# Working on the norm by halves of the tokens, between the blocks of a three-layer kernel

## The chip, the core and the metric

The kernel runs on one core of a Trainium2 chip. The metric is the device time of one execution in microseconds (us); of the kernel before there are three runs, and one more execution that was profiled. TensorE is called PE here, VectorE DVE, ScalarE ACT, GpSimdE POOL, and SP is the engine that issues the weights' DMAs. PEld is PE's weight load.

## What is computed

512 tokens of width 1024 pass through a first block and two layers of a second block. Each part begins with an RMS norm, whose output feeds matmuls, and ends with a projection that is added to x:

```python
h = rms_norm(x, norm_mix)            # first block: mixer, then MLP
x = x + jnp.sum(gate * y, axis=2) @ w_out
h = rms_norm(x, norm_mlp)
x = x + jnp.square(jax.nn.relu(h @ w_up)) @ w_down
...
for l in range(DEPTH_2):             # second block: half FFN, mixer, half FFN
    mod = (c_act @ w_ada[l] + b_ada[l]).reshape(B, N_MOD, D_MODEL)
    h = modulate(rms_norm_2(x, norm_gain[l, 0]), mod[:, 0], mod[:, 1])
    x = x + 0.5 * mod[:, 2] * swiglu(h, ...)
    h = modulate(rms_norm_2(x, norm_gain[l, 1]), mod[:, 3], mod[:, 4])
    x = x + mod[:, 5] * hybrid_mixer(h, ...)
    h = modulate(rms_norm_2(x, norm_gain[l, 2]), mod[:, 6], mod[:, 7])
    x = x + 0.5 * mod[:, 8] * swiglu(h, ...)
```

So a norm of the whole x stands between every two parts: seven times besides the one at the start.

## The kernel before

**Tiling.** x lies in SBUF transposed: 8 chunks of 128 features on the partitions, 512 tokens on the free axis. The tokens are split into nothing smaller in the dense parts. Every dense product is done with a high and a low part of both operands (`h_hi`, `h_lo`, `w_hi`, `w_lo`), as three matmuls of 128x512 per chunk (lines 1035 to 1037, `mm3`). A *group* is one output tile: n chunks, 3n matmuls, accumulated in one PSUM bank. n is 8, or 6 in the last part of a feed-forward (`FFN_PARTS`).

**Order.** `plan` writes one list, `ORDER`, before anything is built, and each engine walks through it and takes its own share in that order. A step of the queue is two chunks of a group (`stretches`). `mm` picks the next bank of the group's ring and notes what must have been read from that bank before. `down_groups` makes the eight groups of a projection: each ends with the addition to x on DVE (L1704), a square on ACT (L1318) and an addition to `n_sum` on DVE (L1637 or L1640), by which the sum of squares for the next norm is built up chunk by chunk. The ring there is banks 4 and 5.

**The norm.** `norm_rest` follows the last of these groups. PE sums `n_sum` over the partitions (L1076, four small matmuls, eight records), ACT takes the root (L1210), DVE inverts it (L1646), PE spreads the inverse over the partitions (L1082), and for each chunk DVE scales x (L1417), ACT makes `h_hi` (L1218) and DVE `h_lo` (L1423). The *first groups* on the new h, three in front of a feed-forward or MLP and two in front of a mixer, are multiplied chunk by chunk as the chunks come, in step with each other. In front of a mixer these are query and key projections, each of which later needs a root of its own: square (L1230), sum on PE (L1090), root (L1238), two reciprocals (L1430) and `r` (L1445) on DVE. `late` puts these steps into the queue, one per step of two chunks, first come first served. `BARE_RING`, banks 5, 6 and 7, serves the projections there.

**Modulation.** `with_ada` strews the products c_act @ w_ada over the groups of a part: `ada_sum` is three DVE operations of 1024 columns on a tile that ACT's queue has loaded. The last one of a set is followed by `coefs` (L1576 to L1584), small operations on `mod`, `norm_a` and `res`. SiLU of c is kept in banks 6 and 7 (`cond`).

**Weights.** SP loads pieces of weights into eight slots (`NR`), POOL splits each into high and low (L1003, L1006), up to six ahead (`NH`). A slot is free once PE has used its piece (`w_used`).

## Time and profile before

| | us |
|---|---|
| median of 3 runs | 3692.1 (3690.52 to 3695.18) |
| the profiled execution | 3694.05 |
| its span | 3692.2 |
| PE busy | 3460.3 (94%) |
| PE weight loads | 2704.8 (73%) |
| POOL busy | 2375.1 (64%) |
| DVE busy | 1424.1 (39%) |
| ACT busy | 758.1 (21%) |
| mean granted clock of PE | 0.971 |

The span is the time from the first to the last instruction of the profiled execution. A matmul's row in a timeline is longer than its share of the time, since matmuls are pipelined: what one costs is read from the distance between two starts. The granted clock is a share of 2.4 GHz; it has two levels, 1.0 and 0.5. "[idle before]" names the idle time of an engine in front of a row and what ended it.

### The profile page before, as it was taken

To read this page: it belongs to the slowest core of one execution; us is meant where nothing else is said; L and a number is where in the kernel's file an instruction comes from. 1 tells how busy PE (TensorE), PEld (TensorE's weight loads), DVE (VectorE), ACT (ScalarE), POOL (GpSimd) and SP (SyncE) were. 2 spreads that over 40 slices of the span, in tenths; PEclk is the share of its full clock that TensorE was granted. 3 is DMA by queue.
4 is the path that set the end of the run, shared out by engine and by line. 5 is a ranking of instruction groups with operands and counts; after the bars stand their busy time and mean duration, and the time that the engine had idled before them with its cause. 6 is when DMAs were issued, how large, how long until landed. Compare 5 with 4: busy or idle time off the path is not lost.

```text
span 3692.2 us, 39941 instructions
## 1 busy us (share of the span) xinstructions
PE 3460.3 (94%) x15930; PEld 2704.8 (73%) x15930; DVE 1424.1 (39%) x2582; ACT 758.1 (21%) x1480; POOL 2375.1 (64%) x1238
## 2 busy tenths in 40 slices
PE   7876999999999998978999999999999889999999
PEld 6553666788878887756777888788876557787887
DVE  5755664243353224564433111232245654322111
ACT  2534332111121001243221100110012432211000
POOL 6413444877768776543668777777774436687775
PEclk9978999999999999999999999999999999999999
DMA  3212122354435443211233223254431112232222
GB/s 134 64 57 69 58 64 72 100 194 165 165 114 205 174 157 114 75 57 50 87 96 100 92 97 97 91 195 166 164 125 64 63 48 86 77 108 86 97 97 74
DMA packets 104185, 387.93 MB, mean 105 GB/s; under 512 B 11824, under 2 KB 12080, under 8 KB 97856
## 3 DMA queue, kind: packets, MB, share of 16 engines
q1 hardware_dynamic: 87984, 292.76, 24.1%
q10 hardware_dynamic: 16016, 92.62, 6.5%
q8 instruction: 127, 2.08, 0.2%
q14 instruction: 58, 0.48, 0.0%
HBM read 383.20 MB, written 2.13 MB: 104 GB/s over the span
## 4 chain that ended last, share of the span: by engine, by line
PE 86%; DVE 9%; ACT 3%; issue 2%; DMA 0%; ACTq 0%; DVEq 0%
PE psum L1035 27%; PE psum L1036 26%; PE psum L1037 26%; PE psum L1103 2%; PE psum L1145 2%; PE psum L1120 2%; DVE rs_t L1430 1%; PE psum L1090 1%; DVE s_sb L1470 1%; ACT s_sb L1256 1%; DVE s_sb L1507 1%; DVE neg_max L1475 1%; ACT sq_t L1230 0%; PE psum L1082 0%; DVE res L1584 0%
## 5 line engine op out<-in xcount | busy, mean ns | idle before, releaser
L1003 POOL TENSOR_TENSOR w_hi<-raw,ones 128x1024 fp32r<-128x1024 f32 (+3 forms) x591 | 1043.5, 1766 | 1142.5 <-PE psum L1037 1133.1
L1006 POOL TENSOR_TENSOR w_lo<-raw,w_hi 128x1024 fp32r<-128x1024 f32 (+3 forms) x591 | 1315.9, 2227 | 46.3
L1035 PE MATMUL psum<-h_hi,w_hi 128*128 128x512 f32 (+1 forms) x2744 | 1123.1, 409 | 52.2 <-DVE r L1445 25.5
L1036 PE MATMUL psum<-h_lo,w_hi 128*128 128x512 f32 (+1 forms) x2744 | 1084.8, 395 | 0.0
L1037 PE MATMUL psum<-h_hi,w_lo 128*128 128x512 f32 (+1 forms) x2744 | 1084.7, 395 | 0.0
L1035 PEld LDWEIGHTS psum<-h_hi,w_hi 128*128 128x128 f32 (+1 forms) x2744 | 523.3, 191 | 209.6 <-issue 47.3
L1037 PEld LDWEIGHTS psum<-h_hi,w_lo 128*128 128x128 f32 (+1 forms) x2744 | 522.8, 191 | 115.6
L1036 PEld LDWEIGHTS psum<-h_lo,w_hi 128*128 128x128 f32 (+1 forms) x2744 | 524.1, 191 | 106.9 <-issue 5.5
L1035 PE MATMUL psum<-a_hi,w_hi 128*128 128x512 f32 x960 | 375.3, 391 | 12.6 <-DVE x L1704 12.6
L1696 DVE TENSOR_TENSOR psum<-g_sb,psum 128x512 f32<-128x512 f32 x120 | 83.5, 696 | 785.6 <-PE psum L1037 699.2
L1036 PE MATMUL psum<-a_lo,w_hi 128*128 128x512 f32 x960 | 374.8, 390 | 0.0
L1037 PE MATMUL psum<-a_hi,w_lo 128*128 128x512 f32 x960 | 374.4, 390 | 0.0
L1378 ACT ACTIVATE g_sb<-psum 128x512 f32<-128x512 f32 x120 | 71.7, 598 | 942.1 <-PE psum L1037 855.5
L1256 ACT ACTIVATE s_sb<-s_sb,neg_max 128x128 f32<-128x128 f32 (+6 forms) x272 | 140.7, 518 | 517.2 <-DVE neg_max L1475 517.1
L1704 DVE SCALAR_TENSOR_TENSOR x<-psum,res,x 128x512 f32<-128x512 f32 x112 | 84.1, 751 | 371.2 <-PE psum L1037 371.1
L1430 DVE RECIPROCAL rs_t<-rs_t 128x256 f32<-128x256 f32 x110 | 187.7, 1732 | 84.0 <-ACT rs_t L1238 83.6
L1035 PEld LDWEIGHTS psum<-a_hi,w_hi 128*128 128x128 f32 x960 | 181.0, 189 | 51.6 <-DVE x L1704 13.9
L1037 PEld LDWEIGHTS psum<-a_hi,w_lo 128*128 128x128 f32 x960 | 181.0, 189 | 37.7
L1036 PEld LDWEIGHTS psum<-a_lo,w_hi 128*128 128x128 f32 x960 | 181.1, 189 | 37.5
L1470 DVE CUSTOM_DVE_ANT_0 s_sb<-psum,bias_t 128x128 f32<-128x128 f32 (+3 forms) x224 | 109.5, 489 | 180.6 <-PE psum L1103 133.6
L1385 ACT ACTIVATE a_hi<-psum 128x512 fp32r<-128x512 f32 x120 | 71.9, 599 | 492.9 <-DVE psum L1696 492.9
L1568 DVE CUSTOM_DVE_ANT_0 ada_t<-ada_t,psum 128x1024 f32<-128x1024 f32 x144 | 167.7, 1215 | 0.0
(189 smaller groups left out, 3256.0 us busy)
## 6 DMA issues: line engine op xcount, KB each, us to landing
raw<-weights_dram SPq DMA_DIRECT2D x489, 512.0 KB, 3.4
ada_t<-ada_dram ACTq DMA_DIRECT2D x48, 1536.0 KB, 7.1
raw<-weights_dram SPq DMA_DIRECT2D x72, 256.0 KB, 2.6
raw<-weights_dram SPq DMA_DIRECT2D x32, 384.0 KB, 3.0
bias_t<-biases_dram ACTq DMA_DIRECT2D x36, 256.0 KB, 2.8
bias_t<-cum_dram ACTq DMA_DIRECT2D x16, 256.0 KB, 3.7
out_dram<-x SPq DMA_DIRECT2D x8, 256.0 KB, 2.0
raw<-weights_dram SPq DMA_DIRECT2D x4, 408.0 KB, 3.1
```

The costliest lines, as they stand in the source:

```text
L1003: nc.gpsimd.tensor_tensor(high, piece, ones[:, 0:1].to_broadcast([P, n]), ALU.mult)\
L1006: nc.gpsimd.tensor_tensor(w_lo[:, p % NR, 0:n], piece, high.bitcast(F32), ALU.subtract)\
L1035: mm(dst, lh, rh, start=first, stop=False)
L1036: mm(dst, lh, rl, start=False, stop=False)
L1037: return mm(dst, ll, rh, start=False, stop=last)
L1103: ins = mm(bank(SCORE_BANKS[half], w), q, k, start=True, stop=u.kind != "att_c2")
L1256: ins = fn(to, s, ACT.Exp, bias=neg_max[:, r:r + 1], accum_out=row_sum[:, r:r + 1])
L1430: v.reciprocal(r, r).then_inc(sem["qk_inverse"], 1)
L1470: v.tensor_tensor_reduce(out=s[:, 0:w], in0=bank(SCORE_BANKS[half], w), in1=tile, scale=1.0, scalar=s[:, w:w + 1] if u.kind == "att_b" els ...
L1568: ins = v.tensor_tensor_reduce(out=part, in0=part, in1=c_bcast, scale=1.0, scalar=0.0, op0=ALU.mult, op1=ALU.add, accum_out=mod_raw[:, l, ...
L1696: v.tensor_tensor(bank(g.bank), g_sb[:, n % 2, :], bank(g.bank), ALU.mult)\
L1704: v.scalar_tensor_tensor(x[:, d, :], bank(g.bank), res_of(which, d), x[:, d, :], ALU.mult, ALU.add)\
```

## The change

At each of the seven places where a projection meets the next norm, the tokens are split into columns 0 to 255 and 256 to 511 for some of the groups:

- `close` takes the place of `down_groups` for the last projection of a part. Its first four groups are as before. The last four are multiplied for the first half of the tokens, one after the other, and then for the second half. Addition to x, square and sum follow by halves. Each of the four pieces of weights stays in its slot until its second pass. During the second pass, the sum, the root and the spread of the first half are in the queue (`norm_sum`, `norm_spread`), and after them the first half's chunks of h, one for every second step (`norm_chunks`).
- `norm_rest` multiplies the first groups for the first half, all eight chunks, and then for the second. In the first pass lie the second half's sum (behind chunk 1), its spread (behind chunk 3) and its chunks of h.
- There are three first groups everywhere, in banks 6, 7, 4 (`UP_FIRST`) or 6, 7, 5 (`MIX_FIRST`), and the other projections behind a mixer's norm use banks 0, 1, 3 (`MIX_RING`) in place of 5, 6, 7. The banks of the norm itself move accordingly.
- ACT may overwrite h as soon as the last group that read h is done (`H_USED`), and no longer only when every piece so far has been used.
- `with_ada` is applied to the up groups alone in a part that ends with `close`. `cond` is now done in both layers, because banks 6 and 7 are taken by first groups.
- The norm at the start stays whole (`WHOLE`).

```diff
+UP_FIRST = (6, 7, 4)
+MIX_FIRST, MIX_RING = (6, 7, 5), (0, 1, 3)
...
-def mm(g, c, end):
-
-    if c == 0:
...
-    put("mm", g, c, end, [READY.get((g.src, i)) for i in range(c, end)])
-    if end == g.n:
+    src = g.src if half < 0 else (g.src, half)
+    put("mm", g, c, end, [READY.get((src, i)) for i in range(c, end)], max(half, g.half))
+    if end == g.n and half != 0:
         if g.ends_piece:
             g.done = ("w_used", tick("w_used", len(g.pieces)))
         else:
             g.done = ("block_done", tick("block_done"))
+        if g.src == "h":
+            H_USED[0] = TOTAL.get("w_used", 0)
         g.after(g)
...
+        return self.sq[c % 2 if half < 0 else 0]
...
+def norm_sum(m, half):
+    n = tick("n_summed")
+    assert tick("n_rooted") == n and tick("n_inverse") == n
+    m.counts[half] = n
+    HELD[m.sq[0]] = ("n_rooted", n)
+    put("nsum", m, half)
...
+def norm_spread(m, half):
+    assert tick("n_spread") == m.counts[half]
+    m.before[half] = take(m.spread)
+    m.used = H_USED[0]
+    put("nspread", m, half)
...
+def norm_chunks(m, half):
+
+    norm_scale(m, 0, half)
+    norm_scale(m, 1, half)
+    norm_low(m, 0, half)
+    yield 0
+    for c in range(1, KC):
+        if c + 1 < KC:
+            norm_scale(m, c + 1, half)
+        norm_low(m, c, half)
+        yield c
...
+    if m.halves == WHOLE:
+        norm_sum(m, -1)
+        norm_spread(m, -1)
+        for c in norm_chunks(m, -1):
+            for g in firsts:
+                mm(g, c, c + 1)
+        return
+
+    second = norm_chunks(m, 1)
     for c in range(KC):
-        if c + 2 < KC:
-            scale(c + 2)
-            if c + 2 == KC - 1:
-                HELD[m.spread] = ("n_scaled", m.scales[KC - 1][0])
-        if c + 1 < KC:
-            put("nlow", m, c + 1)
         for g in firsts:
-            mm(g, c, c + 1)
+            mm(g, c, c + 1, 0)
+        next(m.first, None)
+        if c == 1:
+            norm_sum(m, 1)
+        if c == 3:
+            norm_spread(m, 1)
+        if c >= 4:
+            next(second)
+    for c in range(KC):
+        for g in firsts:
+            mm(g, c, c + 1, 1)
+        next(second, None)
...
+def close(keys, n, src, res, norm):
+
+
+    run_all(down_groups(keys[:4], n, src, res, norm))
+    pieces = {}
+
+    def half_group(d, half):
+        def held():
+            if half == 0:
+                pieces[d] = new_piece(keys[d], n * P)
+            return [pieces[d]]
+
+        def after(g):
+            g.index = tick("x_added")
+            HELD[g.bank] = READY[("x", d)] = ("x_added", g.index)
+            put("xadd", g, d, res)
+            if src == "a":
+                A_FREE[0] = g.done[1]
+            norm_square(norm, d, half)
+        return Group("down", n, src, DOWN_RING, P, held, after, -1, half == 1, half=half)
+
+    run_all([half_group(d, 0) for d in range(4, KC)])
+    norm.first = norm_chunks(norm, 0)
+    for at, _ in enumerate(stretches([half_group(d, 1) for d in range(4, KC)])):
+        if at == n // 2 - 2:
+            norm_sum(norm, 0)
+        elif at == n // 2:
+            norm_spread(norm, 0)
+        elif at > n // 2 and at % 2:
+            next(norm.first, None)
+    flush()
...
+            norm_rest(m, in_banks(groups[:3], UP_FIRST))
...
-        last = part == 3
-        nxt = new_norm((0, 0), *FFN_NORM) if last else None
-        jobs = groups + down_groups([("md", part, d) for d in range(KC)], KC, "a", "one", nxt)
+        keys = [("md", part, d) for d in range(KC)]
+        jobs = groups if part == 3 else groups + down_groups(keys, KC, "a", "one")
         run_all(with_ada(jobs, range(4 * part, 4 * part + 4), 16, ((0, 0), (1, 0))))
-    flush()
+    nxt = new_norm((0, 0), *FFN_NORM)
+    close(keys, KC, "a", "one", nxt)
     return nxt
...
+            norm_rest(m, in_banks(groups[:3], UP_FIRST))
             groups = groups[3:]
             if ada is not None:
-                if l == 1:
-                    cond()
+                cond()
                 ada_load()
                 ada_load()
-        jobs = groups + down_groups([("fd", l, n, part, d) for d in range(KC)], chunks, "a", (l, 2 * n),
-                                    nxt if part == 2 else None)
+        keys, closes = [("fd", l, n, part, d) for d in range(KC)], part == 2 and nxt
+        jobs = groups if closes else groups + down_groups(keys, chunks, "a", (l, 2 * n))
         if ada is not None:
             loads = (range(0, 6), range(6, 12), range(12, 16))[part]
             jobs = with_ada(jobs, [ada + i for i in loads], ada + 16, ((l, 1), (l, 2)))
         run_all(jobs)
         at += chunks
+        if closes:
+            close(keys, chunks, "a", (l, 2 * n), nxt)
     flush()
...
+    q = [normed((l, "qa", i), "query", (l, 0), ("r0", i), MIX_RING) for i in range(4)]
+    k = [normed((l, "ka", i), "key", (l, 1), ("r0", 4 + i), MIX_RING) for i in range(4)]
     order = [q[0], k[0], q[1], k[1], q[2], k[2], q[3], k[3]]
-    norm_rest(mix, order[:2])
-    run_all(order[2:] + token_groups((l, "va"), S, "v0"))
+    norm_rest(mix, in_banks(order[:3], MIX_FIRST))
+    run_all(order[3:] + token_groups((l, "va"), S, "v0", MIX_RING))
     flush()
...
                             tok = slice(g.block * P, (g.block + 1) * P)
                             ins = mm3(bank(g.bank, g.width), hi[:, c, tok], lo[:, c, tok], wh, wl, first, last)
                         else:
-                            ins = mm3(psum[0:g.width, g.bank * S:(g.bank + 1) * S], wh, wl, hi[:, c, :], lo[:, c, :],
-                                      first, last)
+                            ins = mm3(bank(g.bank)[0:g.width, cs], wh, wl, hi[:, c, cs], lo[:, c, cs], first, last)
+                    if half == 0 and g.half < 0:
+                        continue
```

How the queue changes. First, PE's instructions at the last boundary (output projection of the second layer's mixer, `m_hi` and `m_lo`, and then the feed-forward's norm). Before:

```order
L1037 MATMUL psum<-m_hi,w_lo 128x512
L1076 MATMUL psum<-ones,n_sum 128x1 [waits row_max,n_added]
L1076 MATMUL psum<-ones,n_sum 128x1 x3
L1082 MATMUL psum<-cst,n_inv 128x128 [waits n_inverse]
L1082 MATMUL psum<-cst,n_inv 128x128 x3
L1035 MATMUL psum<-h_hi,w_hi 128x512 [waits w_lo,h_lo]
L1036 MATMUL psum<-h_lo,w_hi 128x512
```

Now (lines 1138 to 1140 stand for 1035 to 1037, 1181 for 1076, 1189 for 1082), at the first half's sum, three steps into the second pass of `close`:

```order
L1139 MATMUL psum<-m_lo,w_hi 128x256
L1140 MATMUL psum<-m_hi,w_lo 128x256
L1181 MATMUL psum<-ones,n_sum 128x1 [waits n_added]
L1181 MATMUL psum<-ones,n_sum 128x1
L1138 MATMUL psum<-m_hi,w_hi 128x256
```

and its spread, two steps on, with what surrounds it:

```order
L1138 MATMUL psum<-m_hi,w_hi 128x256 [waits x_added]
L1139 MATMUL psum<-m_lo,w_hi 128x256
L1140 MATMUL psum<-m_hi,w_lo 128x256
L1138 MATMUL psum<-m_hi,w_hi 128x256
L1139 MATMUL psum<-m_lo,w_hi 128x256
L1140 MATMUL psum<-m_hi,w_lo 128x256
L1189 MATMUL psum<-cst,n_inv 128x128 [waits n_inverse,row_max]
L1189 MATMUL psum<-cst,n_inv 128x128
L1138 MATMUL psum<-m_hi,w_hi 128x256
```

The sum and the spread stood one behind the other between the last group of the projection and the first one on h; now 12 matmuls of the other half stand between them, and more behind. Second, DVE's instructions at the end of the first feed-forward of a layer, where the last modulation sum (`ada_t`) and `coefs` (`mod`, `norm_a`, `res`) are. Before, between additions to x (L1704):

```order
L1568 ISA ada_t,mod_raw<-ada_t,psum 128x1024
L1568 ISA mod_raw 128x1
L1568 ISA ada_t,mod_raw<-ada_t,psum 128x1024
L1568 ISA mod_raw 128x1
L1576 TENSOR_TENSOR mod<-mod_raw,lay 128x24
L1580 SCALAR_TENSOR_TENSOR norm_a<-mod,lay 128x8
L1584 TENSOR_SCALAR res<-mod 128x8
L1576 TENSOR_TENSOR mod<-mod_raw,lay 128x24
L1580 SCALAR_TENSOR_TENSOR norm_a<-mod,lay 128x8
L1584 TENSOR_SCALAR res<-mod 128x8
L1704 SCALAR_TENSOR_TENSOR x<-psum,res,x 128x512
```

Now, between products of the up groups (L1811 and L1814, before L1696 and L1699):

```order
L1682 ISA mod_raw 128x1
L1690 TENSOR_TENSOR mod<-mod_raw,lay 128x24
L1694 SCALAR_TENSOR_TENSOR norm_a<-mod,lay 128x8
L1698 TENSOR_SCALAR res<-mod 128x8
L1690 TENSOR_TENSOR mod<-mod_raw,lay 128x24
L1694 SCALAR_TENSOR_TENSOR norm_a<-mod,lay 128x8
L1698 TENSOR_SCALAR res<-mod 128x8
L1811 TENSOR_TENSOR psum<-g_sb,psum 128x512
L1814 TENSOR_TENSOR a_lo<-psum,a_hi 128x512
L1811 TENSOR_TENSOR psum<-g_sb,psum 128x512
L1814 TENSOR_TENSOR a_lo<-psum,a_hi 128x512
L1820 SCALAR_TENSOR_TENSOR x<-psum,res,x 128x512
```

The block is the same; it stood between two of the projection's additions to x, and stands now ahead of the last two products of the part.

## Rows read from the trace of the kernel before

**Rows 1.** The page, parts 1 and 2: PE's busy time, granted clock.

```profile
PE 3460.3 (94%) x15930; PEld 2704.8 (73%) x15930; DVE 1424.1 (39%) x2582; ACT 758.1 (21%) x1480; POOL 2375.1 (64%) x1238
...
PEclk9978999999999999999999999999999999999999
```

**Rows 2.** PE's waits: in total, times, longest (us).

```profile
PE psum L1076 <- DVE n_sum L1640: 15.8, 7, 2.3
PE psum L1035 <- DVE h_lo L1423: 14.1, 6, 2.4
...
PE psum L1035 <- DVE x L1704: 12.6, 3, 6.1
```

**Rows 3.** Timeline of PE, last boundary: start, us, operation, [idle before].

```profile
3319.88 0.39 PE L1037 MATMUL psum<-m_hi,w_lo 128*128 128x512 f32 x1
3322.53 1.05 PE L1076 MATMUL psum<-ones,n_sum 128*128 128x1 f32 x8 [2.26 <-DVE n_sum L1640]
...
3327.77 0.79 PE L1035 MATMUL psum<-h_hi,w_hi 128*128 128x512 f32 x1 [2.36 <-DVE h_lo L1423]
3328.36 0.63 PE L1036 MATMUL psum<-h_lo,w_hi 128*128 128x512 f32 x1
3328.78 0.63 PE L1037 MATMUL psum<-h_hi,w_lo 128*128 128x512 f32 x1
...
3346.15 0.39 PE L1035 MATMUL psum<-h_hi,w_hi 128*128 128x512 f32 x1
```

**Rows 4.** Timeline of all engines in the same boundary, rows of DVE and ACT.

```profile
3320.31 0.75 DVE L1704 SCALAR_TENSOR_TENSOR x<-psum,res,x 128x512 f32<-128x512 f32 x1 [3.27 <-PE psum L1037]
...
3321.15 0.60 ACT L1318 ACTIVATE psum<-x 128x512 f32<-128x512 f32 x1 [4.84 <-DVE x L1704]
3321.77 1.28 ACT L1210 ACT_TABLE_LOAD   x1
3321.78 0.69 DVE L1640 TENSOR_TENSOR n_sum<-psum,n_sum 128x512 f32<-128x512 f32 x1 [0.73 <-ACT psum L1318]
```

**Rows 5.** Stretches: length, busy us (count) by engine, PEclk, DMA.

```profile
726.00:746.00 20.00, 14.82 (x57) 11.86 (x56) 12.99 (x19) 7.63 (x11) 4.77 (x3) 0.74 0.08 26
...
3319.00:3339.00 20.00, 14.81 (x63) 11.78 (x62) 12.99 (x19) 8.91 (x12) 4.53 (x3) 0.83 0.08 27
```

**Rows 6.** Timeline of PE at the first boundary into a mixer.

```profile
1464.14 0.39 PE L1037 MATMUL psum<-a_hi,w_lo 128*128 128x512 f32 x1
...
1486.49 0.39 PE L1035 MATMUL psum<-h_hi,w_hi 128*128 128x512 f32 x1
```

**Rows 7.** The page, part 5: weight loads (busy us, mean ns).

```profile
L1035 PEld LDWEIGHTS psum<-h_hi,w_hi 128*128 128x128 f32 (+1 forms) x2744 | 523.3, 191 | 209.6 <-issue 47.3
```

**Rows 8.** Timeline of PE: matmuls with 408 columns.

```profile
239.03 0.35 PE L1037 MATMUL psum<-w_hi,h_lo 128*128 128x408 f32 x1
...
239.59 0.35 PE L1037 MATMUL psum<-w_hi,h_lo 128*128 128x408 f32 x1
```

**Rows 9.** Groups of DVE, shapes kept apart: one operation at two widths.

```profile
L1470 DVE CUSTOM_DVE_ANT_0 s_sb<-psum,bias_t 128x512 f32<-128x512 f32 x56 | 38.5, 688 | 31.3 <-PE psum L1103 26.1 <-PE psum L1107 4.3
...
L1470 DVE CUSTOM_DVE_ANT_0 s_sb<-psum,bias_t 128x256 f32<-128x256 f32 x56 | 23.6, 422 | 27.1 <-PE psum L1107 17.0 <-PE psum L1103 9.2
```

**Rows 10.** Timelines of DVE and PE at the end of that feed-forward, first layer.

```profile
1442.28 1.21 DVE L1568 CUSTOM_DVE_ANT_0 ada_t<-ada_t,psum 128x1024 f32<-128x1024 f32 x1
...
1453.56 0.75 DVE L1704 SCALAR_TENSOR_TENSOR x<-psum,res,x 128x512 f32<-128x512 f32 x1
...
1447.92 0.39 PE L1037 MATMUL psum<-a_hi,w_lo 128*128 128x512 f32 x1
...
1454.36 0.79 PE L1035 MATMUL psum<-a_hi,w_hi 128*128 128x512 f32 x1 [6.05 <-DVE x L1704]
```

**Rows 11.** Timelines of PE and DVE: a root's sum and its last operation.

```profile
1487.86 1.02 PE L1090 MATMUL psum<-sq_t,cst 128*128 128x512 f32 x2
...
1493.04 0.75 DVE L1445 SCALAR_TENSOR_TENSOR r<-psum,lay,rs_t 128x512 f32<-128x512 f32 x1
```

208 lines of the change are left out of this document (112 added, 96 removed).

## The prediction

> **What bounds the kernel now.** I read the page first, then TensorE's waits, then the timelines around them. PE is busy for 94% of the span, and its granted clock is at or near full in most slices [rows 1]; the chain of waits, the page's fourth part, runs through it as well. So the kernel lasts as long as PE's queue of matmuls, and a change can gain in three ways only: fewer or shorter matmuls, fewer waits of PE, or less time at the lower of the two clock levels. The list of PE's waits shows where the blocks meet: 15.8 us in 7 waits for the sum of squares, 14.1 us in 6 for the first `h_lo`, and 12.6 us in 3 for `x`, the longest of them 6.1 us [rows 2].
>
> One boundary in detail, the last of seven. The last matmul of the down projection starts at 3319.88 and the first one on the new h at 3327.77 [rows 3]. Between them DVE, ACT, DVE and PE hand one chunk to each other: add to x, square, add to the sum (0.75, 0.60, 0.69 us), and the square root needs a table load of 1.28 us that ends after the sum is there [rows 4]. After the gap, matmuls follow each other by 0.43 us (3328.36 to 3328.78), twice the usual distance [rows 3]: the granted clock was 1.2 GHz for a part of the stretch, which the mean of 0.83 over 20 us shows (0.17 x 20 us x 2 = 6.8 us at half) [rows 5]. The clock fell after PE had been idle for most of 7.6 us.
>
> **Part 1: the seven boundaries, a gain.** At full clock one 128x512 matmul costs 0.2267 us (the spacing in the timeline). From the start at 3319.88 to the start at 3346.15 there are 73 of them, the last one of the down projection and the 72 of the three first groups: 26.27 - 73 x 0.2267 = **9.7 us** lost, idle time and half clock together [rows 3]. The other four with FFN banks give 11.1 (the first, whose mean clock is lower, 0.74 [rows 5]), 9.8, 9.7 and 9.7, worked out in the same way. The two boundaries into a mixer have two first groups: 1464.14 to 1486.49 is 22.35, less 49 x 0.2267 = **11.2 us** [rows 6], and 11.2 at the other one. Sum: 11.1 + 9.8 + 3 x 9.7 + 2 x 11.2 = 72.4 us. The change can take all of this away if, at each step, the half that is worked on by DVE and ACT is covered by matmuls of the other half; then the clock has no reason to fall either.
>
> **Part 2: halved matmuls, a cost.** Per boundary the four last chunks (n x 3 matmuls each, n = 8 four times and 6 three times) and the first groups (72) are issued twice with 256 columns. 4 x (96 + 72) + 3 x (72 + 72) = 1104 matmuls become 2208. The trace has no 256-column matmul of this type, so its spacing is bounded. From below: half of 0.2267, 0.113, a cost of nothing. From above: each half still has a full weight load, whose record lasts 0.191 us [rows 7]; if it were the pace, 2 x 0.191 - 0.227 = 0.155 us more for each. Between the two: the 408-column matmuls of the same type follow each other by 0.187 us (239.03 to 239.59 in three steps) [rows 8], so they are already faster than the weight load's record, and a line through 408 and 512 columns (0.038 us for each 100) gives 0.129 at 256. Taking only the columns off at that of the full clock (256 / 2.4 GHz) gives 0.120. I take 0.124, the middle: 2 x 0.124 - 0.2267 = 0.021, times 1104 = **23.5 us**. That a full weight load can be repeated in less than 0.124 is shown by the sums of squares: eight matmuls of one column, each with its own 128-column load, lie in 1.05 us with the last one's own 0.25 [rows 3], so 0.114 apart.
>
> The Trainium skill, page "TensorE: Matmul & The Clock Gate", section on LDWEIGHTS, gives a weight load columns / 1.2, 107 ns for 128 columns; this agrees with the 0.114 of the rows, and by it the load hides behind a 256-column matmul. The same page's "Back-to-back issue gap" speaks against the change: 81 ns at 128 columns and 131 ns at 512 make, interpolated, an estimate of 98 at 256, so that a half would cost three quarters of a whole. The rows here contradict its 512-column figure (0.2267), and its ratio would put 408 columns at 0.20 where the row has 0.187.
>
> **Part 3: the norm's own matmuls, a cost.** The eight records of the sum and the eight of the spread stood in the idle time. Now they lie in PE's busy queue: 16 x 0.114 = 1.8 us, seven times = **12.6 us**.
>
> **Part 4: the small waits that are left.** On DVE, a full chunk's add, square, add takes 3320.31 to 3322.47 = 2.16 us, in which DVE stands still during ACT's square [rows 4]. A half-width operation is shorter by 0.27 us (0.688 against 0.422 for 512 and 256 columns [rows 9]), so the three take 1.4 us; one chunk's scale and low part, of the kind and length of that addition (0.75), come to 2 x 0.48, with the small overlap of starts 0.9. With n = 8 a half group lasts 24 x 0.124 = 3.0 us, and DVE has 1.4 + 2 x 0.9 = 3.2 for it: just about even. With n = 6 it lasts 2.2 us, and DVE has 1.4 + 1.5 x 0.9 = 2.75: it falls behind by half a us in each of three groups. Following both queues step by step, PE waits some 0.2 us at the first sum (the chain of 1.8 us against two steps of 0.74), 1.2 at the second sum (or, in front of a mixer, at the third first group, whose bank 5 waits for the last `x`) and 0.7 at the second spread: 2 us for n = 6, 0.1 for n = 8. 3 x 2.0 + 4 x 0.1 = **6.5 us**. Nothing is queued behind these waits but PE's own matmuls; POOL's splits run up to 6 pieces ahead, and while the four chunks are held for two passes it can still prepare two of the first three groups, and the third in 4.3 us of the 6.6 that three half groups last. So POOL and SP get no new wait that reaches PE.
>
> **Part 5: the modulation sums leave the down projection, a gain.** The last sum with its two sets of coefficients holds DVE from 1442.28 to 1453.56, so that PE, which has only banks 4 and 5 there, stands still from 1447.92 to 1454.36, and then runs at half clock [rows 10]. From 1447.92 to 1464.14 there are 36 matmuls: 16.22 - 8.16 = 8.1 us lost, and 7.9 in the other layer: **16.0 us**. The third wait for `x` in [rows 2] is worth 12.6 - 2 x 6.1 = 0.4. In the changed kernel the same 11.3 us lie behind the ninth of twelve up groups, where the ring has four banks and a group lasts 5.4 us: the delayed product is 2.9 us late at most and is needed two groups later. In the MLP there are only eight groups: the block comes ahead of the products of chunks 6 and 7, which the first down group reads 4 and 5 us after it starts. With a block of 8.5 to 11.3 us that is a wait between 0 and 2.5 us, and I take **1.2 us**.
>
> **Part 6: the mixer's banks, a cost.** Three roots are now due at once, and the queue hands out one part of a root per step of two chunks. The fourth root's sum is issued two steps before a group wants its bank 0. From the start of a root sum to `r` is 1487.86 to 1493.79 = 5.9 us [rows 11], two steps and the sum itself are 3.6: a wait of 2.4 us, where before there were three steps and another sum between. Twice: **4.8 us**. The extra SiLU in the first layer lies on ACT, which has time.
>
> **Sum:** 72.4 + 16.0 + 0.4 - 23.5 - 12.6 - 6.5 - 1.2 - 4.8 = 40.2 us. The profiled execution lasted 3694.05 (its span 3692.2, 1.9 around it), 2 us above the median of 3692.1. 3692.1 - 40.2 = 3651.9, and I say **3652**.
>
> **Rivals.**
> - *The weight load becomes the pace* (slower). Place: all 2208 half matmuls. Price by the load's record: 0.155 x 1104 = 171 instead of 23.5, so 3652 + 148 = 3800. It decides from the point where the gain of 40.2 + 23.5 = 63.7 is used up: 63.7 / 1104 = 0.058 above 0.227 for the pair, a spacing of 0.142. For it: no 256-column row, and the 191 ns. Against it: 408 columns at 0.187 and one column at 0.114. If a half costs three quarters of a whole, 0.170, it is 0.113 x 1104 = 125 and 3753. The skill's gap figures are this last case. Together 9%.
> - *Waits remain and the clock still falls.* If DVE's order costs PE 2 us or more at each boundary, the half-clock part comes back: 9.7 less 7.6 idle = 2.1, seven times = 15 us: 3667. For it: DVE is even or over at n = 6. Against it: PE's idle time is at most a quarter of before in one piece. 12%.
> - *The coefficient stall moves instead of vanishing.* A product late by 11 us stops the up groups, 16 us come back: 3668. Against it: four banks. 6%.
> - *Everything goes better*: spacing 0.113 and no waits, 3652 - 23.5 - 6.5 = 3622. 3%.
>
> **How the numbers follow.** The forecast has 70%, and its own range is that of the spacing (0.113 to 0.135) and the waits (2 to 20 us): 3630 to 3678. That takes in the second and third rival; what is left out is the first one and the last, and some error of the forecast's own. About 0.2%, 7.4 us, is what a measurement of this kernel can tell from no change. Slower by more than that: 9%, the first rival. Within it: 4%, if the spacing is near 0.142. Faster: 87%.
>
> **What would show it.** In the profile of the changed kernel: 256-column rows spaced 0.12 to 0.13 us (right) or 0.17 and more (wrong, part 2); PE's wait list without the 15.8 and 14.1 us, with waits for `n_sum`, `x` or `n_inv` under 2 us; a granted clock of 1.00 in stretches laid over the boundaries; no 6.1 us wait for `x`; about 2.4 us for `r` in each mixer of the second block. It is wrong if 256-column matmuls have a fixed part that neither 408 nor 512 columns show, or if DVE's small operations take longer next to a busy POOL, which in the old boundaries was mostly idle.

## The result, and the profile after

The changed kernel takes **3639.2 us** (3637.1 to 3640.9) beside 3692.1 us before: a ratio of 0.985, 95% interval 0.984 to 0.987. It is faster by 52.9 us where 40 were forecast. Measured again beside the experiments it came out 48.7 and 50.0 us below the kernel before (3641.9 and 3640.9 us, ratios 0.986 both times).

The page of after, parts 1 and 2, against [rows 1]: 1104 more matmuls in about the same busy time.

```profile
PE 3447.4 (95%) x17034; PEld 2746.0 (76%) x17034; DVE 1442.9 (40%) x2757; ACT 777.5 (21%) x1572; POOL 2373.3 (65%) x1238
...
PEclk9988999999999999989999999999999999999999
```

PE's waits in after (us in total, times, longest), against [rows 2]. The 15.8 us for `n_sum` are 1.2, and the 14.1 us for `h_lo` are the 2.4 of the norm at the start. The 12.6 us for `x` are gone; the 2.6 that stand there now are two new waits of 1.3 us, at the third first group in front of each mixer. New are 0.6 us at a spread (L1189) too, and the waits for `r` have grown from 25.5 us in 4 to 29.9 in 6. The waits for `sq_t`, the square that a root is summed from, have shrunk from 41.5 us in 35 to 37.8 in 30.

```profile
PE psum L1138 <- DVE r L1559: 29.9, 6, 7.1
...
PE psum L1138 <- DVE x L1820: 2.6, 2, 1.3
PE psum L1138 <- DVE h_lo L1537: 2.4, 1, 2.4
...
PE psum L1181 <- DVE n_sum L1755: 1.2, 2, 0.8
...
PE psum L1189 <- DVE psum L1530: 0.6, 1, 0.6
```

The last boundary again, timeline of PE in after (start, us, operation), against [rows 3]:

```profile
3261.31 0.50 PE L1181 MATMUL psum<-ones,n_sum 128*128 128x1 f32 x4
3261.67 0.36 PE L1138 MATMUL psum<-m_hi,w_hi 128*128 128x256 f32 x1
...
3262.11 0.28 PE L1138 MATMUL psum<-m_hi,w_hi 128*128 128x256 f32 x1
3262.23 0.28 PE L1139 MATMUL psum<-m_lo,w_hi 128*128 128x256 f32 x1
...
3263.19 0.60 PE L1189 MATMUL psum<-cst,n_inv 128*128 128x128 f32 x4
3263.55 0.36 PE L1138 MATMUL psum<-m_hi,w_hi 128*128 128x256 f32 x1
```

Halves follow each other by 0.120 us (3262.11, 3262.23). The sum of the first half (four records at 3261.31) and its spread (3263.19) stand between matmuls of the second half, and no row has an idle time ahead of it. Two stretches of 20 us laid over boundaries (between the feed-forwards, and the last), after (length, busy us and count of PE, PEld, DVE, ACT, POOL, then PEclk and DMA), against 0.74 and 0.83 in [rows 5]:

```profile
2329.00:2349.00 20.00, 19.92 (x139) 18.51 (x139) 8.22 (x16) 5.03 (x10) 12.12 (x7) 1.00 0.24 83
3246.00:3266.00 20.00, 20.00 (x162) 19.69 (x162) 7.44 (x17) 4.96 (x10) 8.32 (x5) 1.00 0.15 53
```

PE is busy for all or nearly all of them, and the granted clock is 1.00. The stretches over the other five boundaries read the same.

What is new and costs something is in the second block's mixers. Timeline of PE in after, the first of the two:

```profile
1481.41 0.50 PE L1138 MATMUL psum<-h_hi,w_hi 128*128 128x512 f32 x1 [2.21 <-DVE r L1559]
...
1483.11 1.91 PE L1197 MATMUL psum<-sq_t,cst 128*128 128x512 f32 x2
...
1485.24 0.63 PE L1139 MATMUL psum<-h_lo,w_hi 128*128 128x512 f32 x1
1485.67 0.59 PE L1140 MATMUL psum<-h_hi,w_lo 128*128 128x512 f32 x1
```

PE waits 2.21 us for `r`. A little later the matmuls are spaced 0.43 us (1485.24 to 1485.67), the lower clock level of 1.2 GHz, for 3.4 us in all.

**One table for all runs.** Each stretch lies between two marks that every kernel has: from the first matmul of the fourth group of a closing projection, which is whole everywhere, to the first matmul of the fourth group on the new h. Each number is the difference of two starts in the timeline (us; n is the chunks of a closing group; B1 to B7 are the boundaries in order, B3 and B6 those into a mixer, where in the kernel before the coefficient stall lies too; "mixers" is the sum of both stretches from there to the fourth group of the mixer's output projection; "start" is from the first matmul on an h to B1). The third execution of after and the second of five banks, which are left out, repeat B1 to B7 within 0.01.

```
                 B1     B2     B3     B4     B5     B6     B7   mixers  start
n                 8      8      6      8      6      6      8
before         54.62  54.17  57.94  53.23  46.43  57.73  53.24   997.0  679.2
before again   53.34  54.13  57.65  53.23  46.46  57.71  53.23   996.9  676.9
sums moved     54.62  54.52  48.40  53.23  46.44  48.38  53.24   995.2  679.7
cut in place   56.56  56.86  58.20  55.36  49.47  58.11  55.36   999.5  679.0
firsts whole   54.96  54.59  52.07  55.83  50.98  51.97  55.87  1000.6  676.8
close whole    54.83  55.67  47.93  53.91  47.90  47.85  55.63  1005.5  682.4
after          47.50  47.50  42.96  47.50  42.68  42.68  47.50  1005.6  673.2
after again    47.50  47.50  42.95  47.50  42.67  42.68  47.50  1005.5  682.7
five banks     47.50  47.50  42.96  47.50  42.68  42.69  47.50   996.7  680.3
later sum      47.50  47.50  42.58  47.50  42.18  42.31  47.50   993.5  679.9
both small     47.45  47.32  42.39  47.33  42.39  42.39  47.45   996.5  681.1
quarters       82.21  82.21  70.13  82.22  70.14  70.14  82.22  1003.4  673.6
```

Without waits the boundary's stretch is the same to 0.01 us in every execution; with idle time and a falling clock in it, it isn't (B1: 54.62 and 53.34).

In B3 and B6 the marks don't enclose quite the same work. Before has two first groups there, so the sums of two roots lie inside the stretch: one at 1487.86 [rows 11], the other at 1492.84, and the 24 matmuls of the third group, from 1486.49 [rows 6] to 1493.85, take 7.36 us in place of 24 x 0.2267 = 5.44. In after, where B3 ends at 1459.09, these two sums lie behind it (1460.48 and 1465.46). Timeline of PE in after, the first of them:

```profile
1460.48 1.02 PE L1197 MATMUL psum<-sq_t,cst 128*128 128x512 f32 x2
```

So 1.9 us of B3 and as much of B6 in before, before again, sums moved and cut in place belong to "mixers" in the other rows. From before to after B1 to B7 give 59.0 us as they stand and the mixers take back 8.5; for the same work it is 55.2 and 4.7. Either way it is **50.5 us**, in the middle of the three measurements (52.9, 48.7, 50.0).

### The profile page after: what moved, and what is told of

The parts are those of the page before. It is cut to its first block, busy times and chain, and to the rows that moved or that the text cites. A ratio compares the mean times of both kernels' runs of the same rounds, so it can differ in the third digit from the quotient of the medians.

```text
span 3635.8 us, 42471 instructions
## 1 busy us (share of the span) xinstructions
PE 3447.4 (95%) x17034; PEld 2746.0 (76%) x17034; DVE 1442.9 (40%) x2757; ACT 777.5 (21%) x1572; POOL 2373.3 (65%) x1238
## 3 DMA queue, kind: packets, MB, share of 16 engines
q8 instruction: 136, 2.23, 0.2%
HBM read 383.20 MB, written 2.13 MB: 106 GB/s over the span
## 4 chain that ended last, share of the span: by engine, by line
PE 86%; DVE 8%; ACT 3%; issue 2%; DMA 0%; ACTq 0%; DVEq 0%
PE psum L1138 27%; PE psum L1139 26%; PE psum L1140 26%; PE psum L1211 2%; PE psum L1253 2%; PE psum L1228 2%; DVE rs_t L1544 2%; DVE s_sb L1584 1%; PE psum L1197 1%; ACT s_sb L1366 1%; DVE neg_max L1589 1%; DVE s_sb L1621 1%; ACT sq_t L1340 0%; DMA small<-first_small_dram 0%; ACT L1348 0%
## 5 line engine op out<-in xcount | busy, mean ns | idle before, releaser
L1138 PE MATMUL psum<-h_hi,w_hi 128*128 128x512 f32 (+2 forms) x2912 | 1148.5, 394 | 42.7 <-DVE r L1559 29.9
L1139 PE MATMUL psum<-h_lo,w_hi 128*128 128x512 f32 (+2 forms) x2912 | 1108.9, 381 | 0.0
L1140 PE MATMUL psum<-h_hi,w_lo 128*128 128x512 f32 (+2 forms) x2912 | 1108.7, 381 | 0.0
L1138 PEld LDWEIGHTS psum<-h_hi,w_hi 128*128 128x128 f32 (+1 forms) x2912 | 552.5, 190 | 191.0 <-issue 41.9
L1140 PEld LDWEIGHTS psum<-h_hi,w_lo 128*128 128x128 f32 (+1 forms) x2912 | 552.1, 190 | 107.6
L1139 PEld LDWEIGHTS psum<-h_lo,w_hi 128*128 128x128 f32 (+1 forms) x2912 | 553.5, 190 | 99.4 <-issue 6.3
L1138 PE MATMUL psum<-a_hi,w_hi 128*128 128x512 f32 (+1 forms) x1064 | 392.5, 369 | 0.0
L1139 PE MATMUL psum<-a_lo,w_hi 128*128 128x512 f32 (+1 forms) x1064 | 391.8, 368 | 0.0
L1140 PE MATMUL psum<-a_hi,w_lo 128*128 128x512 f32 (+1 forms) x1064 | 391.8, 368 | 0.0
L1811 DVE TENSOR_TENSOR psum<-g_sb,psum 128x512 f32<-128x512 f32 x120 | 83.5, 696 | 734.3 <-PE psum L1140 641.4
L1820 DVE SCALAR_TENSOR_TENSOR x<-psum,res,x 128x512 f32<-128x512 f32 (+1 forms) x132 | 88.4, 670 | 357.5 <-PE psum L1140 357.5
```

The lines of the kernel that those rows point to most:

```text
L1138: mm(dst, lh, rh, start=first, stop=False)
L1139: mm(dst, lh, rl, start=False, stop=False)
L1140: return mm(dst, ll, rh, start=False, stop=last)
L1811: v.tensor_tensor(bank(g.bank), g_sb[:, n % 2, :], bank(g.bank), ALU.mult)\
L1820: v.scalar_tensor_tensor(x[:, d, cs], bank(g.bank)[:, cs], res_of(which, d), x[:, d, cs], ALU.mult, ALU.add).then_inc(sem["x_added"], 1)
```

## The experiments

**1. Is the difference at the start caused by the change?** The profiled executions of before and after already differ by about 6 us ahead of the first changed instruction. Both kernels were profiled again, unchanged.

> The kernel before, unchanged, profiled once more. It is to tell what two executions of the same code differ by. The aligned traces of before and after differ by 5.9 us already ahead of the first changed instruction (the attention stage of the first block, 136 to 210 us), where the code of both is the same. If that is a difference between executions, this one has a median ratio of 1.000 and that stage comes out 2 us or more away from the first profile of before. If it is caused by the change (through the weights' queue, say), this profile has the stage within 0.5 us of the first one's.

> The changed kernel, unchanged, beside the other three. Ratio to before 0.9853 as measured first (interval 0.984 to 0.9866), 3638 to 3640 us. Its second profile tells how much of the difference in the attention stage is there again: by the theory that it is a difference between executions, the 5.9 us ahead of the first changed instruction come out as another number, apart by 2 us or more; by the rival they come out as 5.4 to 6.4 once more.

Measured: 3693.8 us, ratio 1.0005 (0.9996 to 1.0014), and 3641.9, 0.986 (0.985 to 0.988). The 6.0 us of the first pair (679.2 and 673.2) are 5.8 the other way in the second (676.9 and 682.7), and two executions of the same after differ by 9.5 us there. The granted clock differs with it: stretches of the same 85 us, in before, before again, after and after again, one row each:

```profile
130.00:215.00 85.00, 70.04 (x300) 49.48 (x301) 58.68 (x114) 45.72 (x85) 29.40 (x20) 0.90 0.16 49
```

```profile
130.00:215.00 85.00, 69.70 (x318) 48.55 (x318) 60.54 (x119) 47.45 (x88) 29.40 (x20) 0.96 0.16 49
```

```profile
130.00:215.00 85.00, 69.76 (x322) 48.64 (x321) 60.25 (x120) 49.84 (x90) 29.39 (x20) 0.98 0.15 49
```

```profile
130.00:215.00 85.00, 69.57 (x308) 48.13 (x310) 60.47 (x114) 47.22 (x88) 29.14 (x20) 0.94 0.16 49
```

0.90, 0.96, 0.98 and 0.94 for the same code. From 0 to 680 us it is 0.94, 0.94, 0.95 and 0.93; the shortest start has the highest clock and the longest the lowest. Why the clock differs between executions isn't shown. So what is compared from here on is the table, from B1 on, and medians only beside it. The rival (a cause in the change) is out.

**2. The modulation sums alone.** Kernel before, with

```diff
-        jobs = groups + down_groups(..., nxt if part == 2 else None)
+        downs = down_groups(..., nxt if part == 2 else None)
+        closes = part == 2 and nxt
+        jobs = groups if closes else groups + downs
...
+        if closes:
+            run_all(downs)
```

and the same in the MLP.

> The kernel before, with one part of the change alone: in the last part of the MLP and of each layer's first feed-forward the modulation sums and their coefficients are strewn over the up groups and none over the down groups. Theory (the stall of PE on x behind the coefficients vanishes, because the up groups have four banks and are late by 3 us at most): 16.0 + 0.5 us less, so 3675.5 from 3692. Rival (the 11 us of DVE stop the up groups in place of the down groups, and the stall only moves): 3690 to 3692, with a new wait of PE for a product or a_lo of several us.

Measured: 3673.4 us beside 3690.5, ratio 0.995 (0.994 to 0.997), 17.1 us less. In the table B3 and B6 lose 9.5 and 9.4 us, and no wait for `x` or for a product is left in PE's list. The stall vanishes: up to the last matmul of the projection B3 loses 8.1 us, as forecast. The other 1.5 lie in the boundary itself. From that last matmul to the first one on h are 8.74 us before and 8.14 here, and what follows takes 0.9 less, at a mean granted clock of 0.91 in place of 0.87. Why the clock fell for less time there isn't shown. B2 got nothing from the moved sums (54.17 and 54.52), and the mixers are 1.8 us shorter. From B1 on the trace has 20.3 us less, the medians 17.1.

The block is also shorter in its new place. Timelines of DVE and of POOL in this run, from the last part of the last modulation sum through the coefficients:

```profile
1405.48 1.21 DVE L1574 CUSTOM_DVE_ANT_0 ada_t<-ada_t,psum 128x1024 f32<-128x1024 f32 x1
...
1409.01 1.41 DVE L1582 TENSOR_TENSOR mod<-mod_raw,lay 128x24 f32<-128x24 f32 x1
...
1410.66 1.70 DVE L1590 TENSOR_SCALAR res<-mod 128x8 f32<-128x8 f32 x1
1412.40 0.18 DVE L1582 TENSOR_TENSOR mod<-mod_raw,lay 128x24 f32<-128x24 f32 x1
...
1412.82 0.17 DVE L1590 TENSOR_SCALAR res<-mod 128x8 f32<-128x8 f32 x1
```

```profile
1410.47 1.87 POOL L1012 TENSOR_TENSOR w_lo<-raw,w_hi 128x768 fp32r<-128x768 f32 x1
1414.36 1.47 POOL L1009 TENSOR_TENSOR w_hi<-raw,ones 128x768 fp32r<-128x768 f32 x1 [2.02 <-PE psum L1043]
```

and in the kernel before, rows of DVE and then of POOL in the same microseconds:

```profile
1446.99 2.23 DVE L1584 TENSOR_SCALAR res<-mod 128x8 f32<-128x8 f32 x1
1449.26 1.83 DVE L1576 TENSOR_TENSOR mod<-mod_raw,lay 128x24 f32<-128x24 f32 x1
...
1451.32 2.20 DVE L1584 TENSOR_SCALAR res<-mod 128x8 f32<-128x8 f32 x1
...
1446.80 2.40 POOL L1006 TENSOR_TENSOR w_lo<-raw,w_hi 128x1024 fp32r<-128x1024 f32 x1
1449.16 1.89 POOL L1003 TENSOR_TENSOR w_hi<-raw,ones 128x1024 fp32r<-128x1024 f32 x1
1451.13 2.37 POOL L1006 TENSOR_TENSOR w_lo<-raw,w_hi 128x1024 fp32r<-128x1024 f32 x1
```

The operation of 8 columns takes 2.23 us and ends at 1449.22, when POOL's split from 1446.80 ends (1449.20); the next one ends at 1451.09, POOL's at 1451.05; the third at 1453.52, POOL's at 1453.50. In the run with the sums moved POOL pauses from 1412.34 to 1414.36, and the same operations take 0.18 and 0.17 us there (1412.40 and 1412.82). So the long durations are waits for a POOL operation under way. The Trainium skill says so too, page "SBUF — State Buffer", section "SBUF: two separate sides": DVE and GpSimd share a pair of ports, whoever starts first holds it for its whole instruction, and of DVE's operations this concerns those in a two-port mode or with two inputs in SBUF. The trace agrees on the wait (the ends lie within 0.05 us of each other). It doesn't touch every operation: the additions to x, with one input in PSUM, take 0.74 to 0.75 us in before, both for the 20 that start with a POOL operation under way and for the 132 that don't, and those of half width in after take 0.47 to 0.49 either way (28 and 28). So the block is 11.3 us long in [rows 10], where POOL works without a gap, and 7.5 here (1405.48 to 1412.99), where POOL waits between splits; in after it is 7.5 too.

**3. Cutting alone.** Kernel before in its own order, matmuls of the same groups as two of 256 columns back to back:

```diff
+    parts = [slice(0, S // 2), slice(S // 2, S)] if g in SPLIT_UP else [slice(0, S)]
+    for k, q in enumerate(parts):
+        ins = mm3(bank(g.bank)[0:g.width, q], wh, wl, hi[:, c, q], lo[:, c, q],
+                  first and k == 0, last and k == len(parts) - 1)
```

> The kernel before in its own order, but every 128x512 matmul of the last four groups of a closing projection and of the first groups behind each norm (but the one at the start) is issued as two of 256 columns, three and three per chunk. 600 + 456 = 1056 pairs. It costs what splitting alone costs. Theory (spacing of 0.120 as in the profile of after, so 0.0133 us for a pair at full clock and nothing at half clock): 12 to 14 us more, 3705. By the prediction's 0.124 for a half: 22 us more, 3714. Rival (a half costs 0.142 or more when the weight loads of both halves fall due in a row): 61 us more or above, 3753 and up.

Measured: 3706.3 us beside 3690.5, 15.8 more, ratio 1.0045 (1.0032 to 1.0057). The table has 2.12 and 2.13 us in B4 and B7, where 168 pairs at 0.0133 make 2.24. The other boundaries scatter around their share, from 0.3 in B3 to 3.0 in B5. The table's sum is 12.6 for B1 to B7, and the mixers have 2.5 more, for which I have no cause. Timeline of PE, first groups of the last boundary:

```profile
3345.05 0.41 PE L1040 MATMUL psum<-h_lo,w_hi 128*128 128x256 f32 x1
3345.27 0.41 PE L1041 MATMUL psum<-h_hi,w_lo 128*128 128x256 f32 x1
...
3346.86 0.28 PE L1041 MATMUL psum<-h_hi,w_lo 128*128 128x256 f32 x1
3346.98 0.28 PE L1039 MATMUL psum<-h_hi,w_hi 128*128 128x256 f32 x1
```

At half clock the halves stand 0.213 apart (3345.05 to 3345.27), half of 0.427: there cutting costs nothing. At full clock it is 0.120. The forecast's 0.124 is too high and the slower rival is out.

**4. Where does the weight load become the pace?** After, each half matmul as two of 128 columns.

```diff
+    parts = [cs] if half < 0 else [slice(cs.start, cs.start + P), slice(cs.start + P, cs.stop)]
```

> The changed kernel, with every matmul of the halved groups issued as two of 128 columns: 4416 in place of 2208. It finds where the weight load becomes the pace, which was the prediction's slower rival. Theory (a 128-column load can be repeated every 0.112 us, as the norm's own one-column matmuls show, and a 256-column matmul at 0.120 stands just above that): spacing 0.112, so 4416 x 0.112 - 2208 x 0.120 = 230 us more, 3869. Rival (loads never show, a matmul costs columns / 2.4 GHz and 13.3 ns): spacing 0.067, 29 us more, 3668.

Measured: 3858.7 us, 217 more than after's 3641.9 (ratio to before 1.046, 1.044 to 1.047). Timeline of PE:

```profile
3440.03 0.28 PE L1140 MATMUL psum<-m_hi,w_lo 128*128 128x128 f32 x1
3440.14 0.28 PE L1138 MATMUL psum<-m_hi,w_hi 128*128 128x128 f32 x1
3440.25 0.28 PE L1139 MATMUL psum<-m_lo,w_hi 128*128 128x128 f32 x1
```

0.112 us apart, as the load's theory says; B1 gives (82.21 - 5.44 - 1.74) / 672 = 0.1117 (5.44 is the whole fourth group and 1.74 the norm's own matmuls, see part 3 below). One column costs the same (0.114 [rows 3]), so it isn't the columns that set it. The 230 of the forecast left out that the 7.2 us of waits at n = 6 vanish under the longer matmuls, and rounded 0.1117 up: 4416 x 0.1117 - 2208 x 0.120 - 7.2 = 221, which is the sum of the table's B columns. So 256 columns at 0.120 stand only 0.008 above the pace of the load. The forecast's bound from the one-column matmuls, 0.114 [rows 3], was the right row for it; the 0.191 of the load's own record was the wrong one: in this run, too, it lasts 0.19 while the next one starts 0.11 later.

**5. Each part of the idea alone.** After, with the first groups whole:

```diff
-    second = norm_chunks(m, 1)
-    for c in range(KC): ...
+    for _ in m.first:
+        pass
+    norm_sum(m, 1)
+    norm_spread(m, 1)
+    for c in norm_chunks(m, 1):
+        for g in firsts:
+            mm(g, c, c + 1)
```

> The changed kernel with the second half of the idea taken out: the last four chunks of a closing projection are still multiplied by halves, but the three first groups are multiplied whole, behind the sum, spread and chunks of both halves. Theory (without matmuls of the other half beside it, the second half's chain from its last addition to its first h_lo is idle time of PE again, about 6.3 us with operations of half width, and the clock falls and costs another 2.1): 8.4 less 1.0 for matmuls not split and 0.9 for sums in idle time = 6.6 us at each of seven places, so 3639 + 46 = 3685. Rival (the halved projection alone is enough, what is left of the chain is under 3 us and the clock holds): 3650 to 3660.

and with the closing projection whole:

```diff
-    run_all(down_groups(keys[:4], n, src, res, norm))
+    run_all(down_groups(keys, n, src, res, norm))
+    norm.first = norm_chunks(norm, 0)
+    norm_sum(norm, 0)
+    norm_spread(norm, 0)
+    next(norm.first)
```

> The other part alone: all eight groups of a closing projection are multiplied whole, in two banks, and only the norm's sum, spread and chunks and the three first groups go by halves (the second half's spread stands behind chunk 6, since bank 1 is read until then). Theory (the first half's chain starts only after the last whole chunk, so PE is idle for 7.0 us and the clock falls, 2.1 more, while 1.2 for matmuls not split and 0.9 for sums in idle time come off): 7.0 us at each of seven places, 3639 + 49 = 3688. Rival (each part is worth its share and half of the gain stays): 3655 to 3665. If both this and the run with whole first groups come out near 3685, the two parts are worth something together only.

Measured: 3696.4 us with whole first groups, ratio to before 1.001 (1.000 to 1.002), and 3684.1 with a whole projection, 0.998 (0.998 to 0.999). The first came out 11 us above what I had said, the second 4 below; in neither did half of the gain stay. Both contain the moved sums of experiment 2, and the table's B1 to B7 show what the halves add to these: 355.0 us with the sums moved alone (358.8 less the two times 1.9 us of root sums that the other rows have behind the mark), 376.3 with a halved projection, 363.7 with halved first groups, and 318.3 with both. **As built, either part alone makes the boundaries longer, by 21.3 and 8.7 us; together they make them 36.7 us shorter.** Timeline of PE at the last boundary with a whole projection, and the stretch laid over it:

```profile
3315.55 0.39 PE L1148 MATMUL psum<-m_hi,w_lo 128*128 128x512 f32 x1
3318.20 1.01 PE L1189 MATMUL psum<-ones,n_sum 128*128 128x1 f32 x4 [2.27 <-DVE n_sum L1763]
3319.85 1.19 PE L1197 MATMUL psum<-cst,n_inv 128*128 128x128 f32 x4 [0.64 <-DVE n_inv L1770]
3322.70 0.55 PE L1146 MATMUL psum<-h_hi,w_hi 128*128 128x256 f32 x1 [1.65 <-issue]
```

```profile
3316.00:3336.00 20.00, 14.97 (x92) 14.44 (x93) 10.67 (x25) 7.01 (x15) 4.24 (x2) 0.74 0.07 26
```

The same three waits as before stand there, since the first half's chain starts only when the last whole chunk is done, and the clock falls (0.74). With whole first groups it is the second half's chain that nothing covers. PE and ACT there:

```profile
3321.53 0.60 PE L1173 MATMUL psum<-ones,n_sum 128*128 128x1 f32 x4 [1.82 <-DVE n_sum L1747]
...
3321.91 0.47 ACT L1320 ACTIVATE h_hi<-psum,mod 128x256 fp32r<-128x256 f32 x1 [0.89 <-DVE psum L1522]
3322.82 0.47 ACT L1320 ACTIVATE h_hi<-psum,mod 128x256 fp32r<-128x256 f32 x1 [0.44 <-DVE psum L1522]
3323.19 0.25 ACT L1312 ACTIVATE n_root<-psum,eps_t 128x2 f32<-128x2 f32 x1
...
3324.03 1.19 PE L1181 MATMUL psum<-cst,n_inv 128*128 128x128 f32 x4 [1.89 <-DVE n_inv L1754]
```

The half-width sum starts at 3321.53, but ACT takes the root only at 3323.19: two conversions of the first half (`h_hi`, 3321.91 and 3322.82) stand ahead of it in its queue. In [rows 4] the table load is all that stands there. PE's waits for the inverse, with whole first groups and with a whole projection:

```profile
PE psum L1181 <- DVE n_inv L1754: 18.9, 8, 3.7
```

```profile
PE psum L1197 <- DVE n_inv L1770: 5.1, 8, 0.6
```

13.8 us more in all, enough for the 11. By this reading the order in which I had put the steps cost them; no run has the root ahead of the conversions. Without them whole first groups would still be 7.5 us above the kernel with the sums moved, an estimate from these rows (21.3 - 13.8).

**6. The mixers' banks.** After, with

```diff
     norm_rest(mix, in_banks(order[:3], MIX_FIRST))
-    run_all(order[3:] + token_groups((l, "va"), S, "v0", MIX_RING))
+    in_banks(order[3:], (0, 1, 3, 6, 7))
+    run_all(order[3:] + token_groups((l, "va"), S, "v0", MIX_RING))
```

> The changed kernel, but the five other query and key projections behind the mixer's norm take banks 0, 1, 3, 6, 7 in turn in place of 0, 1, 3 alone, the token groups behind them 0, 1, 3 as before. Theory (PE's wait of 2.2 us for r in each mixer of the second block is a wait for a bank, and the 3.4 us at half clock behind it cost 1.7): 3.9 us less in each of two mixers, 3639 - 8 = 3631. Rival (the roots themselves are behind, and PE waits for r or for the bank of the sums a group later): 3637 to 3640, with a wait of 2 us elsewhere in the mixer.

> The run with five banks once more, beside the two below and the changed kernel. By its first measurement 3632.6, the ratio to before 0.983 to 0.985; it should again be 6 to 9 us below the changed kernel, by the 8.3 us that its trace has less in the two mixers (4.14 and 4.16 from the fourth down group of the feed-forward before to the last token group).

> The changed kernel beside these three, so that they can be compared with it on one chip: 3639 to 3642, ratio 0.985 to 0.987.

Measured: 3632.6 and 3632.1 us (ratios 0.984 and 0.983) beside 3640.9 for after (0.986) in the second set. The waits for `r` are back at 25.5 us in 4, as in before, and the stretch of 20 us over the place, first in after and then here, has its clock back:

```profile
1475.00:1495.00 20.00, 17.79 (x66) 12.64 (x64) 13.22 (x11) 3.26 (x5) 9.95 (x7) 0.91 0.16 52
```

```profile
1475.00:1495.00 20.00, 20.00 (x82) 15.11 (x81) 17.03 (x13) 4.56 (x7) 16.69 (x10) 1.00 0.18 56
```

The mixers take 996.7 in place of 1005.6 us, of which 8.3 lie up to the last token group: 2.2 of wait and about 1.7 of half clock in each, and a little. So the wait was one for a bank. The lower clock doesn't come with every such wait: in the run with whole first groups PE waits the same 2.21 us for `r` at 1508.44, and the granted clock from 1502 to 1522 is 1.00.

**7. The waits that are left at n = 6.** Two variants on top of five banks: the second half's sum and spread one chunk later, and with it only three closing chunks halved.

```diff
-        if c == 1:
+        if c == 2:
             norm_sum(m, 1)
-        if c == 3:
+        if c == 4:
             norm_spread(m, 1)
```

> As with five banks, and in norm_rest the second half's sum stands behind chunk 2 and its spread behind chunk 4 (in place of 1 and 3). It is aimed at the waits that are left where n is 6: in the trace of after 0.8 us for n_sum and 0.6 for the spread's bank between the two feed-forwards, 0.4 for n_sum in front of each mixer. Theory (one chunk of three groups, 1.08 us, covers them): 1.4 + 2 x 0.4 = 2.2 us less than with five banks, and the stretch from the fourth down group to the fourth up group between the feed-forwards 41.3 in place of 42.68; 3630. Where n is 8 nothing changes, 47.50. Rival (the second half's first h_lo is now late): waits for h_lo of 0.5 us or more at the start of the second pass, 3633 or more.

> As the run with the later sum, and only the last three chunks of a closing projection are halved, not four. Theory (168 us of matmuls in 512 columns where there were halves: (4 x 24 + 3 x 18) x 0.0133 = 2.0 us less, and DVE still keeps up): 3628, the stretches at n = 8 47.50 - 0.32 = 47.18. Rival (with one group less as cover DVE, which at n = 6 falls behind by half a us in each half group, makes PE wait for x, n_sum or h_lo): at n = 6 stretches longer than those of the run with the later sum by 0.5 us or more, at n = 8 by up to 0.5.

Measured: 3626.3 us, ratio 0.982 (0.981 to 0.984), and 3634.2, 0.984 (0.982 to 0.985). The medians are 7.9 us apart, but the executions overlap (3624.3 to 3632.6 and 3624.8 to 3635.0). The table takes them apart. The later sum takes 0.4, 0.5 and 0.4 us off B3, B5, B6: 1.3 in place of 2.2. PE's waits around B5 in that run:

```profile
PE psum L1190 <- DVE n_inv L1763: 0.9, 1, 0.9
PE psum L1139 <- DVE h_lo L1538: 0.2, 1, 0.2
```

The 0.8 for `n_sum` is gone, but the inverse now comes 0.9 late: the sum starts at 2357.69, and ACT takes the root only at 2361.07, behind four conversions, as in experiment 5. The wait has moved. Three chunks in place of four take 0.05 to 0.18 us off at n = 8, not 0.32; PE's list shows no wait there, and where the rest goes I didn't find. At n = 6 they change the run with the later sum by -0.2, +0.2 and +0.1 us. PE does wait there (0.8 us for `h_lo` and 0.3 for `x` in B5), as the rival said, but in all it loses less than the 0.5 us that the rival asked for.

The mixers of the two runs differ by 3 us, and this isn't scatter from one execution to the next: in the kernels with several profiles the column repeats within 0.1 us (997.0 and 996.9; 1005.6, 1005.5 and 1005.6; 996.7 twice). In the run with the later sum they are 3.2 us shorter than with five banks, and the granted clock in their later part is higher (from 2820 to 2940 us 0.91, and 0.89 with five banks). So its trace has 1.3 us less at the boundaries and 3.2 in the mixers, 4.5 in all, where the medians give 5.8. Why the clock is higher there isn't shown, and with one profile of this kernel I don't count the 3.2 as a gain of the later sum. All executions of both runs are below all four of the changed kernel beside them.

## Why the prediction was right, point by point

The forecast was 3652, with 40.2 us gained; it was 12.8 us too high. The mechanism held at every boundary, and what was off were terms: most of the 12.8 is the price of cutting. Two other terms came out right for a reason that was in part another, and this is said below.

- *Part 1, the boundaries (72.4).* Right. With cutting and the norm's sums taken at their measured size, B1 should give 11.1 - 2.24 - 1.74 = 7.1 and gave 7.12; B4 and B7 9.7 - 3.98 = 5.7 and gave 5.73 and 5.74. B5, with 144 halved matmuls and 2.3 us of waits, should give 3.75 and gave 3.75; B3 and B6, with the stall of part 5 and without the root sums, 13.05 and 13.15 and gave 13.06 and 13.14. The clock held at 1.00. That B1 fits so well is partly chance: its 11.1 comes from an execution with 54.62 there, and the other execution of before had 53.34.
- *Part 2, cutting (-23.5).* Mis-sized. 2 x 0.120 - 0.2267 = 0.0133, times 1104 = 14.7 us. This is 8.8 of the 12.8. The reading that gave 0.120 (take off the columns at full clock, keep what is left of 408) was in the text; I took the middle between it and a line through two points instead. By the Trainium skill's gap figures (page "TensorE: Matmul & The Clock Gate", section "Back-to-back issue gap"), 81 ns at 128 columns and 131 ns at 512, a half would be three quarters of a whole, an estimate interpolated between the two; the rows say 0.53.
- *Part 3, sums in the queue (-12.6).* Right: 47.50 - 24 x 0.2267 - 336 x 0.120 = 1.74 us for each boundary, 12.2 in all.
- *Part 4, small waits (-6.5).* Right in size, 2.6 + 2.3 + 2.3 at n = 6 and nothing at n = 8, 7.2 in all: 42.68 less 40.38 of work in B5. The places are those named (sum, bank 5, spread). The way there was another: DVE doesn't fall behind by half a us in each of three groups. In B5 its additions to x start 0.32 us after the last matmul of a half group for the first six, and 1.84 and 1.80 us after it for the last two (2353.90 and 2356.01), behind the first half's chunks of h. At n = 8 (B4) these two are 0.48 and 0.62.
- *Part 5, modulation sums (+16.4, -1.2).* Right for the stall: with it B3 and B6 come out to 0.01 us, see part 1. In B2 the third wait for `x` is 0.54 us long (1076.43 in before), and the closing projection loses 0.82 around it; with the 0.4 counted, B2 gave 0.5 more than the terms say. The wait for `a_lo` in the MLP didn't come. The block there was shorter (1021.88 to 1029.8, 7.9 us) than my 8.5 to 11.3, because POOL's pauses let DVE's small operations through.
- *Part 6, the mixer's banks (-4.8).* Right in the sum, 4.7 us for the same work, but by luck. The wait was 2.2 where I said 2.4. I had left out that the clock can fall behind it, 1.7 us more each time, which makes 7.8 for both; five banks brought back 8.3 at the place. And I had left out a gain: in before PE waits three times 0.69 us for `sq_t` in each of these mixers (1513.83, 1521.11 and 1528.41 in the first), in after it doesn't.
- Together: 8.8 for cutting, 0.4 for the sums, -0.7 for the waits, 1.2 for the MLP's wait, 0.5 in B2 and 0.1 for the mixers make 10.3 us more than 40.2, so 50.5. The other 2.4 up to the measured 52.9 are within what the start differs by from one execution to the next.
- *The rivals.* The weight load isn't the pace at 256 columns (0.120), but it is at 128 (0.112): the rival was right in kind and wrong in its point. The clock doesn't fall at the boundaries; it does behind the wait for `r` in the mixers. The coefficient stall didn't move. The last sign of being wrong, that DVE's small operations take longer beside a busy POOL, came true for the coefficients and not for the boundary's chain (experiment 2).

## What to carry to other kernels

A serial chain between two dense parts (a norm over everything) was hidden here only when both its neighbours were cut: the half that comes first needs matmuls of the closing part beside it, the half that comes second needs matmuls of the next part. Cutting one side alone gave nothing here, as it was built, and measuring the sides one at a time would have buried the idea. Cutting is cheap as long as a piece stays longer than the repeat of a weight load (0.112 us here, 256 columns at 0.120), and its price should be read from a narrower matmul's spacing less its columns, not from the load's record. And where executions differ at random in one stage, compare marks in the trace that enclose the same work: there, tenths of a us could be told apart. Check that they do enclose it, since steps that run behind the matmuls can slip over a mark, as the root sums did here.
